# Two more load places during the window phase, and the memory operand in groups of four row-blocks

**Trace summary.** How to read it: one execution, slowest core, us unless ns; L and a number is a source line. 1 busy time by engine, 2 the same in 40 slices (tenths; PEclk the granted TensorE clock), 3 DMA queues, 4 the chain that set the end, 5 groups by cost and what they waited for, 6 DMA issues and landing times.

```text
span 895.1 us, 10266 instructions; the slowest of 8 cores (883.9 to 895.1 us)
## 1 busy us (share of the span) xinstructions
PE 763.4 (85%) x3376; PEld 377.3 (42%) x3376; DVE 255.4 (29%) x414; ACT 193.7 (22%) x295; POOL 0.2 (0%) x4
## 2 busy tenths in 40 slices
PE   8899999999999999967999999999666666666663
PEld 7766665565666764322545432333112111111110
DVE  4846221635345402404533132121111111000001
ACT  4754222522233112104421121111000000000001
POOL 0000000000000000000000000000000000000000
PEclk9999999999999999876888889999999999999998
DMA  8988788977889999999999979999999999999993
GB/s 264 339 292 283 262 261 270 320 244 239 283 259 313 334 336 348 299 337 331 345 344 328 334 241 330 346 345 339 336 346 347 334 340 341 345 333 339 344 342 120
DMA packets 42018, 278.16 MB, mean 311 GB/s; under 512 B 5169, under 2 KB 7665, under 8 KB 9137
## 3 DMA queue, kind: packets, MB, share of 16 engines
q1 hardware_dynamic: 39632, 274.85, 91.9%
q10 hardware_dynamic: 2338, 2.66, 1.1%
HBM read 276.97 MB, written 0.52 MB: 310 GB/s over the span
## 4 chain that ended last, share of the span: by engine, by line
PE 55%; DMA 22%; SPq 16%; ACT 2%; issue 2%; DVE 2%; DVEq 0%; ACTq 0%
PE psum L624 23%; PE psum L636 22%; SPq L529 16%; DMA raw<-in_w_gate 8%; DMA raw<-in_w_down 8%; DMA mem_raw<-in_mem 5%; PE psum L617 4%; DMA x_raw<-in_x_win 2%; PE psum L672 1%; PE psum L682 1%; PE psum L705 1%; ACT high L846 1%; PE psum L771 0%; PE psum L778 0%; PE psum L754 0%
## 5 line engine op out<-in xcount | busy, mean ns | idle before, releaser
L624 PE MATMUL psum<-raw,hx 128*64 128x512 f32 x736 | 172.3, 604 | 42.3 <-DMA raw<-in_w_up 23.8
L636 PE MATMUL psum<-high,hl 128*128 128x512 f32 x544 | 134.3, 398 | 5.0 <-ACT high L846 4.8
L624 PE MATMUL psum<-raw,act_op 128*64 128x512 f32 x352 | 85.5, 602 | 49.6 <-DMA raw<-in_w_down 49.6
L636 PEld LDWEIGHTS psum<-high,hl 128*128 128x128 f32 x544 | 101.4, 190 | 35.6 <-issue 15.1
L994 ACT ACTIVATE part<-psum 64x512 f32<-64x512 f32 x57 | 33.7, 592 | 374.5 <-PE psum L624 369.7
L624 PEld LDWEIGHTS psum<-raw,hx 128*64 128x64 f32 x736 | 51.1, 137 | 150.6 <-issue 149.7
L624 PE MATMUL psum<-raw,own_op 128*64 128x512 f32 x448 | 102.4, 597 | 0.0
L1088 DVE TENSOR_TENSOR low<-raw,high 128x1024 fp32r<-128x1024 f32 x48 | 58.3, 1224 | 46.4 <-ACT high L846 44.5
L624 PEld LDWEIGHTS psum<-raw,act_op 128*64 128x64 f32 x352 | 25.0, 136 | 109.2 <-issue 109.1
L636 PE MATMUL psum<-low,hl 128*128 128x512 f32 x272 | 68.4, 390 | 0.3 <-DVE low L1088 0.3
L846 ACT ACTIVATE high<-raw 128x1024 fp32r<-128x1024 f32 x48 | 50.1, 1051 | 51.9 <-PE psum L636 43.2
(11 more groups left out here) (216 smaller groups left out, 517.7 us busy)
## 6 DMA issues: line engine op xcount, KB each, us to landing
raw<-in_w_in SPq DMA_DIRECT2D x75, 1024.0 KB, 11.8
raw<-in_w_gate SPq DMA_DIRECT2D x44, 1024.0 KB, 29.7
raw<-in_w_up SPq DMA_DIRECT2D x44, 1024.0 KB, 32.1
raw<-in_w_down SPq DMA_DIRECT2D x44, 1024.0 KB, 33.6
raw<-in_w_out SPq DMA_DIRECT2D x16, 1024.0 KB, 30.3
raw<-in_w_proj_b SPq DMA_DIRECT2D x8, 1024.0 KB, 16.1
raw<-in_w_proj_a SPq DMA_DIRECT2D x8, 1024.0 KB, 15.3
x_raw<-in_x_win SPq DMA_DIRECT2D x8, 512.0 KB, 15.5
```

The source lines that it names most:

```text
L624: last = pe.matmul(bank[BANK[b]][rows, :], own_operand(b, k), raw[n][:, f], start=k < 2, stop=k >= rows_of(b) - 2)
L636: last = pe.matmul(bank[o], stat_op, w, start=p == FIRST[b] and half == 0 and k == 0 and i == 0, stop=p == END[b] and half == 1 and k == k ...
```

**Timings so far.**

- time, three runs: 899.4 us median (898.92, 899.40, 902.95)
- the profiled execution: 896.62 us; span of its slowest core, core 4: 895.1 us
- spans of the eight cores: 883.9 to 895.1 us
- granted TensorE clock of core 4: 0.950
- TensorE, VectorE, ScalarE busy: 85%, 29%, 22% of the span
- moved by DMA: 278.16 MB, mean 311 GB/s
- the weights' queue (q1): 39632 packets, 274.85 MB, 91.9% of 16 engines' span
- ScalarE's queue (q10): 2338 packets, 2.66 MB, 1.1%
- chain that ended last: PE 55%, DMA 22%, SyncE's queue 16%

**Task.**

```python
h = rmsnorm(x, norm_mix)
proj = h @ w_in          # q_a, f_a, i_a, g_a | q_b, k_b, v_b | gate_a, gate_b
o_a = hgrn2_mixer(q_a, f_a, i_a, g_a, lb, hg_norm)      # gated linear recurrence, chunks of 64 frames
o_b = swa_mixer(q_b, k_b, v_b, positions, sinks)        # window of 128 frames, with sinks
merged = sigmoid(gate_a) * (o_a @ w_proj_a) + sigmoid(gate_b) * (o_b @ w_proj_b)
x = x + merged @ w_out
hx, mem_n = rmsnorm(x, norm_x), rmsnorm(mem, norm_mem)
x = x + cross_attn(hx, mem_n, wq_x, wk_x, wv_x, wo_x)   # 4 heads into the memory
hf = rmsnorm(x, norm_ffn)
x = x + (silu(hf @ w_gate) * (hf @ w_up)) @ w_down      # inner width 5632
return rmsnorm(x, norm_final)
```

**Modification.** Places 0 and 8 become open to loads before the scan's state and the own rows lie there: place 0 for tiles that are multiplied by the end of the block `i 1`, place 8 for tiles that are multiplied by the end of `pb 3`. The own rows are then loaded once the last tile of place 8 is multiplied. The memory lies in groups of four row-blocks, a group's raw (and low) halves side by side, so that one load writes lines of 4 KB in place of 1 KB; `mem_whole` adds a group with one instruction in place of four. The rest of the diff follows these two.

```diff
--- before.py
+++ after.py
@@ -154,7 +154,7 @@
 PLACE, PLACE_FREE = [], []
 for _n, _t in enumerate(TILES):
     _used = {}
-    for _kb in ALWAYS_KB + SCAN_KB + KEYS_KB + WINDOW_KB + MEM_SLOTS_KB + (HIGH_SLOT_KB, MERGED_KB, GATES_KB):
+    for _kb in ALWAYS_KB + SCAN_KB + KEYS_KB + WINDOW_KB + MEM_SLOTS_KB + (HIGH_SLOT_KB, MERGED_KB, GATES_KB, OWN_ROWS_KB):
         _last = [LAST_PIECE[x] for x in range(_n) if PLACE[x] == _kb]
         if _kb in SCAN_KB:
             _last.append(END["i", 1] + SCAN_OUT_BEHIND)
@@ -172,9 +172,16 @@
             else:
                 continue
         elif _kb == MERGED_KB:
-            if LAST_PIECE[_n] <= MEM_CLOSES:
+            if LAST_PIECE[_n] <= END["i", 1]:
+                _last.append(window_done(_kb + SLOT))
+            elif LAST_PIECE[_n] > MEM_CLOSES:
+                _last.append(max(END["wo", 3], END["mk", 0] + 4))
+            else:
                 continue
-            _last.append(max(END["wo", 3], END["mk", 0] + 4))
+        elif _kb == OWN_ROWS_KB:
+            if LAST_PIECE[_n] > END["pb", 3]:
+                continue
+            _last.append(window_done(_kb + SLOT))
         elif _kb == GATES_KB:
             _last.append(GATES_TURNED)
         _used[_kb] = max(_last, default=-1)
@@ -185,6 +192,7 @@
 
 
 MEM_FREE = {kb: max(LAST_PIECE[n] for n, x in enumerate(PLACE) if x == kb and LAST_PIECE[n] <= MEM_OPENS) for kb in MEM_SLOTS_KB + (HIGH_SLOT_KB,)}
+OWN_ROWS_FREE = max(LAST_PIECE[n] for n, x in enumerate(PLACE) if x == OWN_ROWS_KB)
 for _p in (FIRST["mk", 0], FIRST["mk", 0] + 1):
     HI_FREE[SPLIT[_p]] = max(HI_FREE[SPLIT[_p]], MEM_FREE[HIGH_SLOT_KB])
 
@@ -327,7 +335,7 @@
     at(e + 8, ("mem_values_kept",), ("x_out",))
     at(END["xo", 3] + EVAC + 4, ("mean", "x2"), act=1)
     at(END["xo", 3] + EVAC + 6, ("root", "x2"))
-    at(FIRST["pb", 0] + 1, ("x_own_load",))
+    at(OWN_ROWS_FREE + 1, ("x_own_load",))
     for c in range(4):
         at(FIRST["fg", 1] + 2 * c, ("final_row", c))
     for c in range(FF):
@@ -425,9 +433,9 @@
         oa = at("oa", 198, [P, HEADS, OWN])
         m_op = at("m_op", 0, [P, KT, OWN])
         x_own = at("x_own", OWN_ROWS_KB, [P, D])
-        mem_hl = at("mem_hl", MEM_KB, [P, KT, 2, M], F32R)
+        mem_hl = at("mem_hl", MEM_KB, [P, KT // 4, 2, 4, M], F32R)
         mem_op = at("mem_op", MEM_KB, [P, KT, M])
-        mem_raw = at("mem_raw", MEM_KB, [P, KT, 2, M])[:, :, 1, :]
+        mem_raw = at("mem_raw", MEM_KB, [P, KT // 4, 2, 4, M])[:, :, 1]
         mem_squared = at("mem_squared", 4, [P, PK * M])
         mem_total = at("mem_total", 6, [P, PK * M])
         hx = at("hx", 176, [P, KT, OWN])
@@ -511,7 +519,7 @@
                         sp.wait_ge(piece_done, PLACE_FREE[n] + 1)
                     if n == MEM_PLACE_FROM:
 
-                        sp.wait_ge(S("mem_whole"), KT)
+                        sp.wait_ge(S("mem_whole"), KT // 4)
                     if n == KEYS_PLACE_FROM:
 
                         sp.wait_ge(S("state_sum"), 2)
@@ -559,7 +567,7 @@
                     elif name == "pb":
                         pe.wait_ge(S("ob_ready"), 1)
                     elif name in ("mk", "mv"):
-                        pe.wait_ge(S("mem_split" if name == "mk" else "mem_whole"), k + m)
+                        pe.wait_ge(S("mem_split" if name == "mk" else "mem_whole"), k + m if name == "mk" else k // 4 + 1)
                     elif name == "xo":
                         pe.wait_ge(S("ox_ready"), 1)
                     else:
@@ -588,8 +596,8 @@
 
                     name = b[0]
                     if name == "mk":
-                        return [(t, [mem_hl[:, k, 0, t * P:(t + 1) * P], mem_hl[:, k, 1, t * P:(t + 1) * P]],
-                                 [mem_hl[:, k, 0, t * P:(t + 1) * P]]) for t in range(MT)]
+                        return [(t, [mem_hl[:, k // 4, x, k % 4, t * P:(t + 1) * P] for x in range(2)],
+                                 [mem_hl[:, k // 4, 0, k % 4, t * P:(t + 1) * P]]) for t in range(MT)]
                     if name in ("f", "i", "kv"):
                         tiles = range(TT) if name != "kv" else (LAST,)
                         return [(BANK[b] if name == "kv" else t, [hl[:, k, t, 0], hl[:, k, t, 1]], [hl[:, k, t, 0]]) for t in tiles]
@@ -856,12 +864,11 @@
                 def mem_load(j):
 
                     act.wait_ge(piece_done, MEM_FREE[MEM_SLOTS_KB[j]] + 1)
-                    rows = slice(2 * j * PK, 2 * (j + 1) * PK)
-                    act.dma_start(mem_raw[:, rows], a["mem"][:, rows]).then_inc(S(f"mem_in{j}"), 16)
+                    act.dma_start(mem_raw[:, j], a["mem"][:, 4 * j:4 * (j + 1)]).then_inc(S(f"mem_in{j}"), 16)
 
                 def x_own_load():
 
-                    act.wait_ge(piece_done, window_done(OWN_ROWS_KB + SLOT) + 1)
+                    act.wait_ge(piece_done, OWN_ROWS_FREE + 1)
                     act.dma_start(x_own[lower, :], a["x_own"]).then_inc(S("x_own_in"), 16)
                     act.dma_start(g_row, a["norm_final"]).then_inc(S("final_in"), 16)
 
@@ -1007,9 +1014,9 @@
                     else:
 
                         act.wait_ge(operand_ready, TURN["oa", 1] + 1)
-                    act.activation(mem_squared[:, :].rearrange("p (k n) -> p k n", k=PK), mem_raw[:, i * PK:(i + 1) * PK], ACT.Square).then_inc(S("mem_squared"), 1)
+                    act.activation(mem_squared[:, :].rearrange("p (k n) -> p k n", k=PK), mem_raw[:, i // 2, i % 2 * PK:(i % 2 + 1) * PK], ACT.Square).then_inc(S("mem_squared"), 1)
                     for k in range(i * PK, (i + 1) * PK):
-                        act.activation(mem_hl[:, k, 0, :], mem_raw[:, k, :], ACT.Copy, scale=gains[:, 3 * KT + k:3 * KT + k + 1]).then_inc(S("mem_hi"), 1)
+                        act.activation(mem_hl[:, k // 4, 0, k % 4, :], mem_raw[:, k // 4, k % 4, :], ACT.Copy, scale=gains[:, 3 * KT + k:3 * KT + k + 1]).then_inc(S("mem_hi"), 1)
 
                 def keys_kept():
                     act.wait_ge(piece_done, END["mk", 0] + 1)
@@ -1148,7 +1155,7 @@
                         dve.tensor_copy(mem_total[:, :], mem_squared[:, :]).then_inc(S("mem_added"), 1)
                     for k in range(i * PK, (i + 1) * PK):
                         dve.wait_ge(S("mem_hi"), k + 1)
-                        dve.scalar_tensor_tensor(mem_hl[:, k, 1, :], mem_raw[:, k, :], gains[:, 3 * KT + k:3 * KT + k + 1], mem_hl[:, k, 0, :].bitcast(F32),
+                        dve.scalar_tensor_tensor(mem_hl[:, k // 4, 1, k % 4, :], mem_raw[:, k // 4, k % 4, :], gains[:, 3 * KT + k:3 * KT + k + 1], mem_hl[:, k // 4, 0, k % 4, :].bitcast(F32),
                                                  ALU.mult, ALU.subtract).then_inc(S("mem_split"), 1)
                     if i == X_PARTS - 1:
                         dve.wait_ge(S("mem_added"), X_PARTS)
@@ -1428,9 +1435,8 @@
 
                     if i == 0:
                         dve.wait_ge(piece_done, END["mk", 0] + 1)
-                    for k in range(4 * i, 4 * i + 4):
-                        dve.tensor_tensor(mem_op[:, k, :], mem_hl[:, k, 0, :].bitcast(F32), mem_hl[:, k, 1, :].bitcast(F32), ALU.add).then_inc(S("mem_whole"), 1)
-                        dve.wait_ge(S("mem_whole"), k + 1)
+                    dve.tensor_tensor(mem_op[:, 4 * i:4 * i + 4], mem_hl[:, i, 0].bitcast(F32), mem_hl[:, i, 1].bitcast(F32), ALU.add).then_inc(S("mem_whole"), 1)
+                    dve.wait_ge(S("mem_whole"), i + 1)
 
                 def mem_values_kept():
                     dve.wait_ge(piece_done, END["mv", 0] + 1)
```

**Forecast.** The stream of weights was taken to set the end, with DMA fully busy from 540 to 800 us. Unused transfer time of 5.4 + 6.2 = 11.6 us at most, taken as about 9.5, gave 890 us, range 884 to 899.

**After the run.** Run time went down by 0.76%.

| | before | after |
|---|---|---|
| time, median of 6 runs each | 899.16 us (897.69 to 902.95) | 892.81 us (891.70 to 894.96) |
| ratio, 95% interval | | 0.9924 (0.9905 to 0.9944) |
| the profiled execution, span of its slowest core | 896.62, 895.1 us | 892.70, 891.2 us |
| spans of the eight cores | 883.9 to 895.1 us | 886.5 to 891.2 us |
| VectorE instructions; DMA packets | 414; 42018 | 402; 40482 |

What follows compares the result with a forecast made beforehand.

Steps and rivals of the forecast that it cites:

- The main cause: At the first square of the memory: ScalarE's 21.34 us stop holds up m_op, TensorE idles 15.42 us, places stay full.
- The estimate that loads in 4 KB lines land in at most half the time: Memory's 512 KB loads: landing in at most half of 23.6 to 41.4 us, removing most of the stall.
- The step that failed: Places 0 and 8: two loads, 2 MB or about 6 us of stream, go ahead; alone lost again from 500 to 540.
- The sum: Whole kernel: TensorE gains up to 15.4 us, the stream 11.6 us at most; the smaller holds, about 9.5 us taken.
- The second term: From 500 to 540 us: DMA shares 0.86 and 0.83 leave 6.2 us of transfer time free, places full, TensorE late.
- The first: From 240 to 280 us: DMA shares 0.81 and 0.92 leave 5.4 us of transfer time free while loads wait for places.
- The forecast's smaller hold: The mem_whole additions: fewer, larger ones release their places a few us sooner.
- The forecast's way to a slower kernel: First residual addition: memory's places free later, own rows land late, stall grows some 6 us, 905 us; slower had chance 0.08.

**Why the prediction was right, and where it missed.**

The forecast was 890 us (884 to 899), faster; measured were 892.81 us, from 899.16.

- **The main cause holds, and is shown.** The kernel is faster mainly because ScalarE no longer stands waiting for the memory where TensorE needs what comes behind it. The forecast was that the memory's late landing stops ScalarE, that this stops TensorE, and that the stream of weights then stands because TensorE releases its places late. In the kernel before, ScalarE, which works in order, stood 21.3 us at the first square of the memory on the slowest core; the evacuation behind it (the copy of a finished sum out of PSUM) came late, and TensorE idled 15.4 us. On the four cores with a granted clock near 0.8 after that, the places were still full from 500 to 540 us and the DMA share fell to 0.80 to 0.85. With the wait moved out of the way and nothing else changed (the steps that square and split the memory, `mem_part`, 6 to 14 pieces later in the order), the kernel took 0.9947 of its time, about 4.8 of the 6.35 us, and the hole was closed. With the wait put back beside the two new places, the gain was nil (0.9995), TensorE idled 20.0 us and the hole was there again; the whole change, measured beside that run, took 0.9932.
- **The estimate that loads in 4 KB lines land in at most half the time** held: 12.9 us at the median after 37.8, for the same 512 KB among the same weights. With the lines, groups and the merged addition alone the loads were issued when they had been before and landed in 14.4 us; the kernel took 0.9929 of its time, and ScalarE found the memory landed. The Trainium skill says in "DMA: Bandwidth & Descriptors", under "Queues, rings and completion order", that a DMA engine takes turns between the queues with work, a packet at a time. The trace agrees that a load on ScalarE's queue does not stand behind the weights' backlog: in the kernel before the own rows, 512 KB in 8 KB lines, landed in 10.7 us while the 1 MB tiles of `w_out` took 30.3.
- **The step that failed: the two places counted as early loads alone, which "would be lost there again".** The two places as the diff has them do more than that. By keeping place 16 in use longer they move the memory's first load from piece 163 to 177 and the step that waits for it from 183 to 197, out of the way. Alone they took 0.9901 of the time, although the memory's loads still took 28.5 us to land. Each half of the change removes the same stop; the forecast credited it to the lines alone, and had this move only as a danger, that the memory's places come free later. They did, and the step moved along with them. The mechanism behind the step is supported (no gain with the wait put back), but not measured apart, as that run's stop was longer than the one of the kernel before.
- **The size was 3 us too large.** The sum was 5.4 us of free transfer time from 240 to 280 us and 6.2 us from 500 to 540, less some: 9.5; measured 6.35, 5.0 to 8.5 by the interval. Three things bear on it. The second term was read as 6.2 us from core 4, the slowest; the stop moved out of the way, and nothing else, gave about 4.8 us (3.0 to 6.5). The first was read from core 4 too and not fully used: over the eight cores 4.8 us were free and 3.3 of them were used, and the kernel with the two places alone took 893.13 us where the one with the memory's steps moved alone took 896.55, 3.4 us apart; they differ in the early loads, and a little in when the memory lands. And the time is that of the slowest core: four of eight had no second hole (spans 883.9 to 887.8 us), so closing it brings the others only up to these; this third point is argued. What each of the three took off the 9.5 us was not measured apart. The forecast's smaller hold, that fewer additions of the memory release its places a few us sooner, was given no price; from the start of the first to the end of the last they took 8.2 us in place of 9.7, and no run shows what that is worth.
- **The two traces alone would have misled.** The mean of the eight spans is the same in both, 889.5 and 889.4 us, while the rate from 700 to 800 us was 338 to 340 GB/s in the one and 335 to 337 in the other. That is not the change: the kernel before, traced again, had 334 to 338, the changed kernel, traced again, 339 to 340.
- **The forecast's way to a slower kernel** (own rows landing late, 905 us) did not come: they were issued at 360.9 us in place of 354.2, landed 15.0 us after that, and the first addition that needs them came at 395.4 us.

Open: what each half of the change adds to the other. The two places alone measured 0.9901 (0.9877 to 0.9925), the memory's groups alone 0.9929 (0.9904 to 0.9955), the whole change 0.9924 and 0.9932, with intervals that overlap, and not beside each other.

**What to carry to other kernels.**

A wait costs by where it stands in an in-order engine's program as much as by when the data land: look at what is queued behind it, and try moving the step as well as making the transfer faster (0.9947 and 0.9929 of the time here). When two parts of a change could each remove the same wait, their gains do not add; and a change of buffer placement may move steps that are hung on when a buffer comes free. Loads put ahead of a saturated stream can be lost again where a later stop fills all buffers (0.9995 here); find the last stretch where the DMA share is under 1.00 first, and on every core, as only four of eight had it here.

**What the runs showed of the hardware.**

The line length of a small load weighs heavily on how long it takes among large ones: 512 KB in 1 KB lines took 23.6 to 41.4 us to land beside a full queue of 8 KB lines, and in 4 KB lines, issued within 0.5 us of the same times, 9.3 to 17.3 us, though the engines' time for that queue hardly changed (its share went from 1.1% to 1.0%). What lies ahead on the same queue counts too: the own rows, 512 KB in 8 KB lines, landed in 10.7 us when they were issued ahead of the memory, and in 32.5 us with the two places alone, where they were issued behind two loads of it in 1 KB lines, 3 us after the second.

With all cores streaming and every DMA engine busy (share 1.00), a core got 334 to 340 GB/s from 700 to 800 us, and which of these varied by about 1% from execution to execution, whatever the kernel. The Trainium skill gives in "HBM Reference", "Specifications (TRN2)", about 358 GB/s for each core of a pair when both stream; these runs stay 5 to 7% below that.

The granted clock differed by pairs of cores (0.81 on cores 2 and 3 from 410 to 500 us of the changed kernel, where 2.4 GHz is 1.00), in kernels with and without the stop, so the stop is not needed for it. During the stop, with TensorE nearly idle from 395 to 410 us, it was 0.50 to 0.55 on all cores of the kernel before, that is about 1.2 GHz.
